# A pair of output tiles behind the last weighted sums instead of ahead of them

### Which function is being tuned?

```python
def peer_ffn(h, w_query, subkeys, u_table, v_table):     # first block, experts (one block of 128 tokens)
    ...
    u = u_table[experts]
    hid = gelu(einsum('nkd,nd->nk', u, xb)) * gates
    return einsum('nk,nkd->nd', hid, v_table[experts])   # the weighted sums

def second_block(x, ...):
    h = rmsnorm_2(x, norm_g)
    q, k, v, z_a, u_b, v_b, z_b, g_a, g_b = split(einsum('bsd,de->bse', h, w_in))
    y_a = stick_breaking_attention(q, k, v) * silu(z_a)
    y_b = spatial_gating(gelu(u_b), gelu(v_b), ...) * silu(z_b)
    merged = sigmoid(g_a) * (y_a @ w_up_a) + sigmoid(g_b) * (y_b @ w_up_b)
    x = x + einsum('bsd,de->bse', merged, w_out)         # "wo" in the kernel
    return rmsnorm_2(x, final_norm_g)
```

### What does the change do?

Of the four pairs of `wo` for block 2 and the first half, the last is taken out of the last step of the expert stage, where it stood between `mix` and `rows`, and put behind `rows`. Step `hu` is split: `hv` has the VectorE and ScalarE work on rows, `hu` the turning on TensorE and VectorE's work on the turned columns. The pair stands between `hv` and `hu` of the last half. Its loads now also stand behind `ldlast` (the load of the norm's weights) in SyncE's order.

```diff
-    put(FIRST_HALF, ("ldhalf",), ("hu", h))
+    put(FIRST_HALF, ("ldhalf",), ("hv", h), ("hu", h))
...
-    for i, pair in enumerate(pairs_of(tiles("wo", g, 0) + tiles("wo", g, 1))):
+    for i, pair in enumerate(pairs_of(tiles("wo", g, 0) + tiles("wo", g, 1))[:-1]):
         put(t + 27 + i, *pair)
...
-    rows = [[("hu", b)], tiles("q2r", g), tiles("k2r", g), [("qt", b)], tiles("v2", g), [("kt", b)]]
+    rows = [[("hv", b)], tiles("wo", POST[1], 1)[2:], [("hu", b)], tiles("q2r", g), tiles("k2r", g), [("qt", b)], tiles("v2", g), [("kt", b)]]
...
-                elif name == "hu":
+                elif name == "hv":
                     tables(ACT.Exp)
                     half_scales(s[1])
...
                     V.tensor_tensor(an[r, 0:W], scratch[r, 0:W], weights, ALU.mult).then_inc(u_ready, 1)
+
+            def half_columns(b):
+
+                m = half_index(b)
                 ps = cut(bank()[:, :], 4, P)
                 for c in range(2):
                     last = V.tensor_tensor(turned((b,))[:, 4 * c:4 * c + 4, :], ps[:, :, cell(b, c)],
...
+                elif name == "hv":
+                    half_rows_up(s[1])
                 elif name == "hu":
-                    half_rows_up(s[1])
+                    half_columns(s[1])
```

### What did one profiled run look like?

One profiled execution on the slowest core, in us unless ns is written; L12 is line 12 of the kernel. 1 busy time (PEld: TensorE's weight loads), 2 busy tenths in 40 slices (PEclk: granted clock), 3 DMA queues, 4 the chain that ended last, 5 costly groups with the idle time before them and its releaser, 6 DMA issues.

```text
span 1913.6 us, 27894 instructions
## 1 busy us (share of the span) xinstructions
PE 1492.9 (78%) x10478; PEld 789.7 (41%) x10478; DVE 1343.3 (70%) x3627; ACT 681.4 (36%) x1296; POOL 598.2 (31%) x530
## 2 busy tenths in 40 slices
PE   7986786668787876687468988878876766999987
PEld 7555453226454443244045433323333433444354
DVE  4347787966789899875876678997768666644433
ACT  3223433324343266132341224522223254542153
POOL 1003333433243343434434333343323342223100
PEclk9988998679898998879599998579997957999999
DMA  7549999999998999999999999999999999999997
GB/s 224 208 132 396 416 417 418 420 416 413 407 411 349 391 418 390 387 419 415 421 412 409 418 417 390 350 386 418 418 414 405 398 421 384 415 366 394 386 389 284
DMA packets 130535, 734.02 MB, mean 384 GB/s; under 512 B 14944, under 2 KB 16640, under 8 KB 64864
## 3 DMA queue, kind: packets, MB, share of 16 engines
q0 software_dynamic: 74304, 537.80, 68.9%
q1 hardware_dynamic: 56096, 194.43, 26.5%
HBM read 730.07 MB, written 2.10 MB: 383 GB/s over the span
## 4 chain that ended last, share of the span: by engine, by line
PE 35%; DMA 29%; DVE 24%; ACT 6%; issue 5%; POOL 2%; SPq 0%; DVEq 0%; POOLq 0%; ACTq 0%
DMA uv_rows<-in_peer_uv,small 21%; PE pa L1142 18%; PE pb L1142 10%; DMA wbuf<-in_wt 8%; DVE uv_rows L2350 8%; PE py L1142 6%; ACT area L1615 2%; ACT L1609 2%; POOL uv_rows L2648 2%; DVE tk L2360 1%; DVE tk L2361 1%; ACT small L1615 1%; DVE small L2254 1%; DVE small L2337 1%; DVE area L2502 1%
## 5 line engine op out<-in xcount | busy, mean ns | idle before, releaser
L2648 POOL DMA_INDIRECT uv_rows<-in_peer_uv,small x512 | 590.1, 1153 | 1195.7 <-PE py L1142 969.5
L2350 DVE CUSTOM_DVE_ANT_0 uv_rows<-uv_rows,xrep 128x1024 f32<-128x1024 f32 x512 | 614.1, 1222 | 179.9 <-DMA uv_rows<-in_peer_uv,small 177.1
L1142 PE MATMUL py<-uv_rows,tk 64*32 64x512 f32 (+1 forms) x5120 | 340.4, 615 | 294.6 <-DVE tk L2361 294.1
L1142 PE MATMUL pa<-wbuf,area 128*128 128x512 f32 (+3 forms) x1200 | 383.4, 523 | 27.5 <-DMA wbuf<-in_wt 19.7
L1615 ACT ACTIVATE small<-small 128x2 f32<-128x2 f32 (+5 forms) x338 | 73.0, 217 | 831.5 <-DVE small L2350 793.2
L1609 ACT ACT_TABLE_LOAD x254 | 325.9, 1283 | 5.5 <-DVE small L2530 1.0
L1142 PEld LDWEIGHTS pa<-wbuf,area 128*128 128x128 f32 (+2 forms) x1200 | 156.5, 173 | 249.9 <-issue 204.9
L1142 PEld LDWEIGHTS py<-uv_rows,tk 64*32 64x32 f32 x5120 | 71.7, 115 | 446.6 <-DVE tk L2361 394.2
L1142 PE MATMUL pa<-area,wbuf 128*128 128x256 f32 (+2 forms) x1280 | 235.4, 342 | 22.7 <-issue 11.0
L1142 PEld LDWEIGHTS pa<-area,wbuf 128*128 128x128 f32 x1280 | 201.8, 199 | 78.0 <-issue 40.8
L1615 ACT ACTIVATE area<-pa 128x512 f32<-128x512 f32 (+8 forms) x240 | 88.4, 394 | 222.9 <-PE pa L1142 210.8
(11 more groups left out here) (285 smaller groups left out, 1243.3 us busy)
## 6 DMA issues: line engine op xcount, KB each, us to landing
wbuf<-in_wt SPq DMA_DIRECT2D x312, 512.0 KB, 8.4
uv_rows<-in_wt SPq DMA_DIRECT2D x36, 512.0 KB, 9.2
uv_rows<-in_peer_uv,small POOLq DMA_INDIRECT x512, 13.4
wbuf<-in_skT SPq DMA_DIRECT2D x11, 256.0 KB, 7.7
h<-in_x SPq DMA_DIRECT2D x4, 512.0 KB, 7.0
out<-h SPq DMA_DIRECT2D x3, 512.0 KB, 8.0
area<-in_finw SPq DMA_DIRECT2D x2, 512.0 KB, 9.1
area<-in_masks POOLq DMA_DIRECT2D x1, 512.0 KB, 3.9
```

What stands on the lines that cost most here:

```text
L1142: return nc.tensor.matmul(o, l, r, start=start, stop=stop, skip_group_check=True)
L2350: last = V.tensor_tensor_reduce(uv_rows[:, n % RING, 0:D], uv_rows[:, n % RING, 0:D], xrep[:, b % 2, tokens_of(n), :], 1.0, 0.0, ALU.mult, ...
L2648: nc.gpsimd.indirect_dma_start(uv_rows[:, n % RING, :], None, t["peer_uv"], bass.IndirectOffsetOnAxis(ap=expert_ids[:, c:c + 1].bitcast(U3 ...
```

### How long did it take before?

| | |
|---|---|
| median of 3 runs | 1912.31 us (1911.22 to 1914.51) |
| profiled execution | 1915.45 us, span 1913.6 us |
| busy share of the span | TensorE 78%, VectorE 70%, ScalarE 36%, GpSimd 31% |
| last two of 40 slices (1866 to 1914 us), data moved | 389 and 284 GB/s |
| whole span, data moved | 384 GB/s on average |
| one tile of weights, `wbuf<-in_wt` | 512 KB, 8.4 us from issue to landing (median) |

### What was expected?

Loads at 408 GB/s were taken to bind behind TensorE, so its 1.6 us gain counted nothing and the loads' delay gave +2.8 us (0.15%): 1915.1 us, between 1912.6 and 1917.4; faster 0.06, same 0.63, slower 0.31.

### Faster or slower?

About level: a run takes 0.31% more time than it did.

| | before | changed |
|---|---|---|
| first comparison, median | 1912.31 us (7 runs) | 1918.0 us (7 runs), ratio 1.0031, 95% interval 1.0019 to 1.0043 |
| second comparison, with the experiments | 1914.21 us (35 runs) | 1915.89 us (12 runs), ratio 1.0010, 0.9999 to 1.0021 |
| profiled execution | 1915.45 us, span 1913.6 us | 1913.91 us, span 1912.1 us |

The changed kernel came out slower by 5.7 us in the medians of the first comparison and by 1.7 us in those of the second, whose interval just includes no change. The traces are read from a mark instead: the end of the next to last weighted sums, which is 1815.58 us before and 1813.82 us after.

A forecast was written before the change was run, and what follows sets the result against it.

The forecast's parts named there:

- TensorE's gain: Last expert step: turning starts near 1824.2 instead of 1825.84 us, 1.6 us won on TensorE, not reaching the end.
- a perhaps: At the turning: perhaps more than 1.6 us won if TensorE's clock does not fall as behind the 3.37 us idle.
- The loads 2.8 us later: Last half's third and fourth tile loads and seven behind start 2.8 us later; the 1867.3 us landing moves by as much.
- TensorE's wait for the last weights: Before the last sums: TensorE idles some 1.7 us, from 1815.5 us until the weights are ready at 1817.2 us.
- The other side: Norm's weights load, ahead of the pair's, holds back last sums by 1.3 us: +4.1 us, 1916.4 us; slower given 0.31.
- the tail's 2.8 us: Stretch to the end: the later loads lengthen the whole time by 2.8 us, or 0.15%.

### Why was the prediction wrong in its time, and which of its steps held?

Two places in the traces serve as marks here. The first, called the mark, is the end of the next to last weighted sums, up to which all kernels do the same work on TensorE; the tail is what lies behind it. The other is a step of TensorE some 54 us into the tail, the second turning of stick weights. There were eight traces: one of the kernel before, two of the changed kernel, and five of kernels with one part altered.

**The main cause.** The changed kernel is slower because its stream of weight loads starts later. The moved pair of output tiles holds two of the four tile buffers. The last half's third and fourth tile go into these two, and SyncE issues loads in order. With the pair behind the last sums those two loads, and the seven behind them, start later: the seven at 8.3 and 7.7 us behind the mark in two traces, against 6.3 to 6.5 in three with the pair ahead. From there the loads run without a gap at some 410 GB/s and TensorE waits for tiles, so the delay arrives whole: the second turning came 1.8 us later (55.9 against 54.1 us, means of two and three traces). Two runs show that it is this and not TensorE's order. With TensorE's old order and only those loads held, by 4.8 us, the second turning came 6 us later, and the kernel took 1920.4 us against 1914.0. With the moved pair, but the first seven loads of the last half put into places that nothing blocks, the second turning came 4.5 us earlier than in the changed kernel, and the kernel took 1910.65 us against 1915.89.

This cause accounts for 1.8 us. The other 4 us of the first comparison are taken up at the end of this part.

**TensorE's gain, foretold as 1.6 us, that cannot reach the end: right, and more was won than foretold.** The turning started 2.5 and 3.1 us earlier in the two traces. The clock is part of it, named in the prediction as a perhaps. Stretch 1825 to 1835 us, before and then changed:

```profile
1825.00:1835.00 10.00, 8.31 (x48) 4.78 (x50) 3.40 (x11) 2.96 (x12) 0.00 (x0) 0.66 1.03 413
```

```profile
1825.00:1835.00 10.00, 8.45 (x68) 4.10 (x64) 1.40 (x4) 1.78 (x6) 0.00 (x0) 1.00 1.01 406
```

Behind 3.4 us of idling the granted clock averaged 0.66, a mixture of 1.2 and 2.4 GHz (it was 0.50 from 1827 to 1833 us); behind the moved pair it stayed at 2.4 GHz. The first 64 products of the last half took 9.8 us before, and 7.1 us with the pair moved and the first loads in free places. The Trainium skill, page "TensorE: Matmul & The Clock Gate", part 1, puts the array at 1.2 GHz when idle and at 2.4 GHz when busy; both rows agree. All this TensorE gave back as waits for tiles, 3.9 and 4.9 us in the two traces of the changed kernel against 0.2 us before.

**The loads 2.8 us later: right in kind, too large.** They started 1.4 to 2.0 us later. The term that was mis-sized is TensorE's wait for the last weights, taken as 1.7 us from the trace before. It was 0.90 and 0.30 us, that is 0.8 and 1.4 us less, and by just these the 2.8 us were too large. The weights were ready sooner, as the last dot product began 1.1 and 1.7 us ahead of the mark, where it was 0.3 us before. The last dot product before and then changed, with the mark at 1815.58 and 1813.82 us:

```profile
1815.29 1.23 DVE L2350 CUSTOM_DVE_ANT_0 uv_rows<-uv_rows,xrep 128x1024 f32<-128x1024 f32 x1 [2.49 <-DMA uv_rows<-in_peer_uv,small]
```

```profile
1812.75 1.23 DVE L2350 CUSTOM_DVE_ANT_0 uv_rows<-uv_rows,xrep 128x1024 f32<-128x1024 f32 x1 [2.04 <-DMA uv_rows<-in_peer_uv,small]
```

With the load of the norm alone moved ahead it began 0.4 us ahead, so that load is not the reason. What the reason is was not tried; the five traces with the pair ahead of the sums also differ, from 0.2 to 1.1 us.

**The other side, the norm's load holding back the last sums for a sum of +4.1 us: not so.** That load alone moved ahead gave a ratio of 0.9992 (0.9982 to 1.0002), and in the changed kernel the last sums waited less for their weights than was counted, not more.

**The time: 1915.1 us was forecast, at most 1917.4; 1918.0 us was measured.** The step that failed is the one from the tail to the median: that the medians of two sets of runs would differ by the tail's 2.8 us, with 2.3 us of room above. The tail was 1.8 us longer, and the medians differed by 5.7 us in the first comparison and by 1.7 us in the second. The tail's 1.8 us is 0.1% and lies in the second interval (0.9999 to 1.0021), not in the first (1.0019 to 1.0043); that the second median comes so near it is in part luck, as that interval reaches from -0.2 to +4.0 us.

The rest of the first difference, some 4 us, is not in the tails of the traces, and not just ahead of them either: the last four rounds of sums up to the mark, during which the loads that stand in another order are issued, took 25.5 us in all eight traces. The mark itself came at 1810.9 to 1817.2 us. Most of this spread is far older. A turning ahead of every step that any of the kernels alters began between 1455.9 and 1461.4 us; the late one is that of the kernel before, an early one that of the kernel with only the norm's load moved:

```profile
1461.42 1.97 PE L1234 MATMUL pb<-ident,an 128*128 128x128 f32 x8
```

```profile
1455.93 1.97 PE L1234 MATMUL pb<-ident,an 128*128 128x128 f32 x8
```

So executions differ by 5.5 us before the change can act. Whether such chance made up the other 4 us is not shown: the first interval, whose lower end is 3.6 us, speaks against it, and of the first comparison's seven executions of the changed kernel only the shortest has a trace. It stays open. That the changed kernel is slower at all rests on the first comparison and on the tail; the second by itself does not show it.

### What carries over to other kernels?

Before moving work that holds buffers, look at who waits for them: in an in-order queue of loads one blocked load delays all behind it, also those whose places have long been free. Where the stretch behind is bound by the stream of loads, as here, time won on the compute engine comes back as waits, and the start of that stream is what counts. Letting the first loads go to places that nothing holds turned the same move from a loss (1915.89 us) into a gain (1910.65 us, with 1914.21 us for the kernel before).

### What was not expected of the hardware?

Executions of one program differ by more than this change is worth: the kernel before took 1910.2 to 1918.3 us in 35 runs. A part of it is seen at the end. From the second turning of stick weights to the end the eight traces took 42.7 to 45.5 us, and the granted clock goes with it. In every trace TensorE idles 2.7 us there, waiting for ScalarE. In two traces the clock stayed at 1.00 behind this, and they took 42.7 us. In the six others it fell; in the lowest stretch of 5 us it was 0.66 to 0.75 in four (44.1 to 44.4 us) and 0.50 in two (45.5 us). Both orders of the pair are among the two and among the six. One that stayed at 1.00, with only the norm's load moved:

```profile
1880.00:1885.00 5.00, 5.00 (x57) 3.77 (x54) 2.50 (x7) 1.37 (x4) 0.00 (x0) 1.00 1.03 410
```

One that fell to 0.50, with the step split and nothing moved:

```profile
1880.00:1885.00 5.00, 4.70 (x28) 3.17 (x29) 1.33 (x5) 1.35 (x6) 0.00 (x0) 0.50 1.03 412
```
